# Gated linear unit by halves, S5 units one at a time with their sums in PSUM, on an 8-core decoder block

**Profiler page.** How to read it: one execution, slowest core, us unless ns; L and a number is a source line. 1 busy time by engine, 2 the same in 40 slices (tenths; PEclk the granted TensorE clock), 3 DMA queues, 4 the chain that set the end, 5 groups by cost and what they waited for, 6 DMA issues and landing times.

```text
span 2590.7 us, 43621 instructions; the slowest of 8 cores (2578.3 to 2590.7 us)
## 1 busy us (share of the span) xinstructions
PE 2208.8 (85%) x14948; PEld 1033.4 (40%) x14948; DVE 1479.2 (57%) x2166; ACT 784.8 (30%) x1178; POOL 955.0 (37%) x968
## 2 busy tenths in 40 slices
PE   1001989899989999899989999999989998999987
PEld 0000444444444444444444444444444444444443
DVE  5501757375656657374656657375656657465653
ACT  1000441135213441135313441145213441234213
POOL 3000514255053614254063614264154615164153
PEclk6555999899989999899989999899989999899989
DMA  9996323273415523272315523262316422251312
GB/s 122 130 121 179 114 82 107 74 244 74 135 38 188 187 82 106 80 239 74 135 39 194 180 82 107 89 229 73 139 47 196 166 89 99 92 194 41 131 49 91
DMA packets 81685, 313.27 MB, mean 121 GB/s; under 512 B 9728, under 2 KB 9728, under 8 KB 80896
## 3 DMA queue, kind: packets, MB, share of 16 engines
q1 hardware_dynamic: 51264, 186.71, 21.7%
q10 hardware_dynamic: 28800, 104.87, 12.9%
q0 software_dynamic: 1408, 18.91, 6.6%
HBM read 295.74 MB, written 52.46 MB: 134 GB/s over the span
## 4 chain that ended last, share of the span: by engine, by line
PE 70%; DVE 9%; issue 5%; DMA 5%; POOL 5%; another core or an unknown queue 4%; ACTq 1%; ACT 1%; POOLq 0%; DVEq 0%; SPq 0%
PE ps L271 40%; PE ps L277 9%; PE ps L351 7%; PE ps L440 7%; DVE s5b L847 5%; PE ps L303 2%; PE ps L309 2%; DMA xin<-x 2%; POOL s5b L1022 2%; DMA y<-xin 2%; PE ps L287 1%; PE ps L294 1%; POOL hsh L1036 1%; ACTq L449 1%
## 5 line engine op out<-in xcount | busy, mean ns | idle before, releaser
L271 PE MATMUL ps<-xnT,ring 128*128 128x512 bf16 x5120 | 1163.3, 382 | 180.1 <-DVE xnT L810 149.7
L271 PEld LDWEIGHTS ps<-xnT,ring 128*128 128x128 bf16 x5120 | 496.1, 98 | 770.2 <-issue 200.3
L533 ACT ACTIVATE gate<-ps 128x512 bf16<-128x512 f32 x384 | 228.4, 597 | 672.4 <-PE ps L271 659.1
L1022 POOL TENSOR_TENSOR s5b<-s5b,EC 128x1024 f32<-128x1024 f32 x64 | 164.4, 2568 | 623.9 <-DVE s5b L847 623.9
L847 DVE TENSOR_TENSOR_SCAN s5b<-RHO,carry,s5b 128x128 f32<-128x128 f32 x512 | 321.8, 699 | 11.1 <-DVE s5b L838 11.1
L351 PE MATMUL ps<-wvo,xnT 128*128 128x512 bf16 x1024 | 236.2, 385 | 17.2 <-ACT vn L573 17.2
L271 PE MATMUL ps<-gusz,ring 128*128 128x512 bf16 x1024 | 232.8, 379 | 13.0 <-DVE gusz L861 12.8
L440 PE MATMUL ps<-wvo,vn 128*128 128x512 bf16 x1024 | 222.3, 379 | 0.0
L810 DVE SCALAR_TENSOR_TENSOR xnT<-s5b,gn,rs_bc 128x1024 bf16<-128x1024 f32 x64 | 117.9, 1864 | 138.8 <-DMA rs_bc<-rsd 127.1
L894 DVE BATCH_NORM_STATS2 bn<-ps 128x6 f32<-128x512 f32 x64 | 44.7, 699 | 229.3 <-ACT ps L566 229.3
L942 DVE SCALAR_TENSOR_TENSOR tq<-gq,ps 128x512 bf16<-128x512 bf16 x64 | 44.0, 688 | 217.1 <-ACT gq L533 214.3
(11 more groups left out here) (115 smaller groups left out, 2363.1 us busy)
## 6 DMA issues: line engine op xcount, KB each, us to landing
ring<-wsc SPq DMA_DIRECT2D x224, 512.0 KB, 3.9
xin<-x ACTq DMA_DIRECT2D x128, 512.0 KB, 5.9
s5b<-xT ACTq DMA_DIRECT2D x64, 512.0 KB, 5.3
wvo<-wsc SPq DMA_DIRECT2D x64, 512.0 KB, 7.5
y<-xin SPq DMA_DIRECT2D x64, 512.0 KB, 4.9
wsc<-wblk POOLq DMA_DIRECT2D x36, 512.0 KB, 87.2
rs_bc<-rsd ACTq DMA_DIRECT2D x8, 512.0 KB, 7.0
gate<-par SPq DMA_DIRECT2D x1, 550.0 KB, 5.1
```

What stands on the lines that cost most here:

```text
L271: ins = pe.matmul(bank(bk), lhsT=w[:, 256 * k + o:256 * k + o + 128], rhs=rhs[:, k, 512 * h:512 * h + 512], start=(k == 0), stop=(k == 7))
L533: act.activation(out=out, in_=bank(bk), func=func, scale=scale).then_inc(kind_act, 1)
L1022: pool.tensor_tensor(out=a, in0=b, in1=ecb, op=ALU.mult).then_inc(pool_u1, 1)
```

**Starting point.**

| what | value |
|---|---|
| median of 3 runs | 2608.49 us (2607.7 to 2873.47) |
| the profiled execution, its own time | 2592.25 us |
| its span, slowest core (core 3) | 2590.7 us |
| spans of all cores | 2578.3 to 2590.7 us |
| PE busy in the span | 2208.8 us (85%) |
| DVE, ACT, POOL busy | 1479.2, 784.8, 955.0 us |

**Task.**

```python
xn = rmsnorm(h, norm_gain[l])
proj = jnp.einsum('bsd,dc->bsc', xn, w_in[l])
u_a, v_a, z_a, x_b, z_b, g_a, g_b = jnp.split(proj, SPLITS, axis=-1)
y_a = gmlp_spatial_gating(jax.nn.gelu(u_a), jax.nn.gelu(v_a), ...)
y_a = jnp.einsum('bsc,cd->bsd', y_a * jax.nn.silu(z_a), w_a_down[l])
y_b = s5_scan(x_b, ...)                 # h_t = Abar h_{t-1} + Bbar u_t;  y_t = Re(C h_t) + D u_t
glu_p, glu_q = jnp.split(jnp.einsum('bsc,ce->bse', jax.nn.gelu(y_b), w_glu[l]), 2, axis=-1)
y_b = glu_p * jax.nn.sigmoid(glu_q)
y_b = jnp.einsum('bsc,cd->bsd', y_b * jax.nn.silu(z_b), w_b_down[l])
merged = jax.nn.sigmoid(g_a) * y_a + jax.nn.sigmoid(g_b) * y_b
h = h + jnp.einsum('bsd,de->bse', merged, w_out[l])
return rmsnorm(h, final_gain)
```

**Modification.**

- The S5 units are worked one by one. `unit(u)` on DVE multiplies the input by ES into one `s5b` buffer, then multiplies it by EC in place in PSUM, adds and subtracts in place in PSUM, and scans from PSUM into the same `s5b` buffer. Units take `s5b` buffers 0 to 2 in turn; buffer 3 is POOL's own. PSUM is free for the next `states` only when its units are scanned.
- `states(0)` goes behind ZA tile 0 (it was 1), `states(1)` behind tile 9 (it was 7). Units 4 to 7 follow `ad` 1, 2, 3 and 4 on DVE.
- MID: the half-0 tiles of `ad` 0 and 1 come first, then `s5_out(0)`, then the half-1 tiles; `states(3)` moves two tiles forward.
- The four GLU units of half 0 stand ahead of `s5_out(1)`, gates `gb` 3 and the four units of half 1 behind it. A `bd` tile of half 0 waits for the 4 products of its half, one of half 1 for all 8.
- ACT issues loads 2, 3 and 4 behind ZA tiles 5, 7 and 9. POOL does `stats_finish` behind the fourth layer norm.

The diff, cut to its core:

```diff
-END = [("gb", 3), ("bd", 0), ("bd", 1), ("gb", 4), ("bd", 2), ("gb", 5), ("bd", 3), ("bd", 4), ("gb", 6), ("bd", 5), ("gb", 7), ("bd", 6), ("bd", 7)]
...
+    ("bd", 0, 0), ("bd", 1, 0), ("bd", 2, 0), ("gb", 4, 0), ("bd", 0, 1), ("bd", 1, 1), ("gb", 4, 1), ("bd", 2, 1), ("gb", 5, 0), ("gb", 5, 1),
...
+NTH = {"ga": {}, "ad": {}, "gb": {}, "bd": {}}
+for kind_, ct_, h_, _ in MID + [("gb", 3, 0, 0), ("gb", 3, 1, 1)] + END:
+    NTH[kind_][ct_, h_] = len(NTH[kind_]) + 1
...
         if blk < GL:
             return pe_mid["gb"], 16 * st + 4 * (blk - GB) + 4
         if blk < BD:
-            return pe_gp, 8 * st + 4 * (blk - GL) + 4
+            return pe_gp, 8 * st + 2 * (blk - GL) + 6
...
+    def unit_in(u):
+        return ps[:, 2048:4096].rearrange("p (s g r c) -> p s g r c", s=4, g=2, r=2)[:, :, u % 2, :, :]
+
+    def unit_buf(u):
+        return s5b[:, u % 3, :].rearrange("p (s r c) -> p s r c", s=4, r=2)
+
+    turn = s5b[:, 3, :].rearrange("p (s r c) -> p s r c", s=4, r=2)
...
-                if i == 1:
+                if i == 0:
                     pe.wait_ge(dve_xb, 8 * st + 8)
                     states(0)
-                if i == 7:
-                    pe.wait_ge(dve_rot, 8 * st + 2)
+                if i == 9:
+                    pe.wait_ge(dve_scan, 8 * st + 2)
                     states(1)
...
+            last = {}
+            for m, (kind, ct, h, bk) in enumerate(MID):
+                if m < 4:
+                    pe.wait_ge(act_vn, 8 * st + 7 + m // 2)
+                else:
+                    pe.wait_ge(*mid_free(st, *last[bk]))
+                last[bk] = (kind, ct, h, bk)
+                if kind == "ad":
+                    pe.wait_ge(dve_sp, 16 * st + 8 * h + 8)
+                tile({"ga": GA, "ad": AD, "gb": GB}[kind], ct, h, gusz if kind == "ad" else xnT, bk).then_inc(pe_mid[kind], 1)
+
...
-                if p == 4:
+                        pe.wait_ge(dve_sp, 16 * st + 5 + hd)
+                    spatial(1, hd, 4 + hd % 4)
+                if m == 9:
+                    pe.wait_ge(dve_sp, 16 * st + 16)
                     s5_out(0)
-                if p == 5:
+                if m == 11:
                     pe.wait_ge(act_y, 8 * st + 4)
                     states(2)
-                if p == 11:
-                    pe.wait_ge(dve_rot, 8 * st + 6)
+                if m == 21:
+                    pe.wait_ge(dve_scan, 8 * st + 6)
                     states(3)
...
+            def glu(g, bq, free_q, free_p):
+                ct, h = g % 4, g // 4
+                w = block(GL + ct // 2)
+                pe.wait_ge(*free_q)
+                tile4(w, 128 * (ct % 2), ub_t, h, bq)
+                pe.wait_ge(*free_p)
+                tile4(w, 256 + 128 * (ct % 2), ub_t, h, bq + 1).then_inc(pe_gp, 1)
...
+            glu(0, 0, mid_free(st, *last[0]), mid_free(st, *last[1]))
+            glu(1, 2, mid_free(st, *last[2]), mid_free(st, *last[3]))
+            glu(2, 0, (act_gq, 8 * st + 1), (dve_gp, 8 * st + 1))
+            glu(3, 2, (act_gq, 8 * st + 2), (dve_gp, 8 * st + 2))
             s5_out(1)
-
+            pe.wait_ge(act_gq, 8 * st + 3)
+            tile(GB, 3, 0, xnT, 0).then_inc(pe_mid["gb"], 1)
+            pe.wait_ge(dve_gp, 8 * st + 3)
+            tile(GB, 3, 1, xnT, 1).then_inc(pe_mid["gb"], 1)
+            pe.wait_ge(act_y, 8 * st + 8)
+            glu(4, 2, (act_gq, 8 * st + 4), (dve_gp, 8 * st + 4))
+            glu(5, 4, (act_y, 8 * st + 8), (act_y, 8 * st + 8))
+            glu(6, 6, (act_y, 8 * st + 8), (act_y, 8 * st + 8))
+            glu(7, 0, (act_gb, 16 * st + 7), (act_gb, 16 * st + 8))
+
...
-                if nxt and i < 3:
-                    stats_load(st + 1, 2 + i)
+                if nxt and i in (5, 7, 9):
+                    stats_load(st + 1, (i - 1) // 2)
...
+            for g in range(4):
+                glu_tanh(g, 2 * (g % 2))
+            y_evict(1)
...
+            for h in range(2):
+                gate_evict("gb", 3, h, h)
+            for g in range(4, 8):
+                glu_tanh(g, (2, 4, 6, 0)[g - 4])
...
+            def unit(u):
                 G = u % 4
-                S4 = ps[:, 2048:4096].rearrange("p (s g r c) -> p s g r c", s=4, g=2, r=2)[:, :, G % 2, :, :]
-                a, b = unit_bufs(u)
+                n = 8 * st + u
+                a, b = unit_in(u), unit_buf(u)
                 ecb, esb = unit_rot(G)
                 dve.wait_ge(pe_ws, 4 * st + u // 2 + 1)
-                if u < 2:
+                if u < 3:
                     dve.wait_ge(dve_xn, 8 * st + 8)
-                if st or u >= 2:
-                    dve.wait_ge(pool_h, 8 * st + u - 1)
-                dve.tensor_tensor(out=a, in0=S4, in1=ecb, op=ALU.mult)
-                dve.tensor_tensor(out=b, in0=S4, in1=esb, op=ALU.mult).then_inc(dve_rot, 1)
-
-            def scan(u):
-                G = u % 4
-                n = 8 * st + u
-                a, b = unit_bufs(u)
-                dve.wait_ge(dve_rot, n + 1)
+                else:
+                    dve.wait_ge(pool_h, n - 2)
+                dve.tensor_tensor(out=b, in0=a, in1=esb, op=ALU.mult).then_inc(dve_rot, 1)
+                dve.wait_ge(dve_rot, 2 * n + 1)
+                dve.tensor_tensor(out=a, in0=a, in1=ecb, op=ALU.mult).then_inc(dve_rot, 1)
+                dve.wait_ge(dve_rot, 2 * n + 2)
...
-            rotate(0)
-            rotate(1)
-            scan(0)
-            scan(1)
-            rotate(2)
-            rotate(3)
-            scan(2)
-            scan(3)
+            for u in range(4):
+                unit(u)
...
+                                             in1=bank(bk), op0=ALU.add, op1=ALU.mult).then_inc(dve_ad, 1)
+                    if h == 1 and 1 <= ct < 5:
+                        unit(3 + ct)
+
...
             pool.wait_ge(dve_scan, n + 1)
+            if n:
+                pool.wait_ge(pool_h, n)
+            if u == 0:
+                pool.wait_ge(dve_xn, 8 * st + 8)
...
-            if st + 1 < nst:
-                stats_finish(st + 1)
             for i in range(8):
+                if i == 4 and st + 1 < nst:
+                    stats_finish(st + 1)
...
-                h, ct = g % 4 // 2, 2 * (g // 4) + g % 2
+                h, ct = g // 4, g % 4
```

More of the change, by code:

```diff
@@ L186, in n_out, with mid_free @@
         return 16 * (st * R_PASS[res_buf(C)] + 1 + C // NX)
-    def mid_free(kind, st, ct, h):
-        n = 16 * st + 2 * ct + h + 1
-        return {"ga": act_ga, "gb": act_gb, "ad": dve_ad, "bd": dve_bd1}[kind], n
+    def mid_free(st, kind, ct, h, _):
+        return {"ga": act_ga, "gb": act_gb, "ad": dve_ad, "bd": dve_bd1}[kind], 16 * st + NTH[kind][ct, h]
     ringf = ring[:].rearrange("p r c -> p (r c)").bitcast(F32)
@@ L365, in pe_program @@
                         spatial(0, hd, 6 + hd % 2)
[L367 to L371, removed]
-                    else:
[L373 to L387, removed]
-                if p == 4:
@@ new lines, in pe_program @@
+            pe.wait_ge(act_y, 8 * st + 8)
[3 more added lines that the diff above has]
+            glu(7, 0, (act_gb, 16 * st + 7), (act_gb, 16 * st + 8))
+            for e, (kind, ct, h, bk) in enumerate(END):
+                if e < 8:
+                    pe.wait_ge(*((dve_gp if e % 2 else act_gq), 8 * st + 5 + e // 2))
+                else:
+                    pe.wait_ge(*mid_free(st, *END[e - 8]))
+                if kind == "gb":
+                    tile(GB, ct, h, xnT, bk).then_inc(pe_mid["gb"], 1)
+                else:
+                    pe.wait_ge(pool_gm, 8 * st + 4 * h + 4)
+                    tile4(block(BD + ct // 4), 128 * (ct % 4), szb, h, bk).then_inc(pe_mid["bd"], 1)
@@ L599, in y_evict @@
                                    func=AF.Gelu_apprx_tanh).then_inc(act_y, 1)
-            for p, (kind, ct) in enumerate(MID):
+            for m, (kind, ct, h, bk) in enumerate(MID):
                 if kind != "ad":
-                    for h in range(2):
-                        gate_evict(kind, ct, h, 2 * ((p + 1) % 2) + h)
-                if p == 4:
+                    gate_evict(kind, ct, h, bk)
+                if m == 11:
                     y_evict(0)
@@ L608, in act_program, with glu_tanh @@
                         res_load(st, C)
-            y_evict(1)
-            for g in range(8):
+            def glu_tanh(g, bk):
                 if g >= 2:
@@ L910, in dve_program, with glu_gate @@
             dve.wait_ge(pe_sp, 16 * st + 16)
[L911 to L915 removed]
+            for m, (kind, ct, h, bk) in enumerate(MID):
+                if kind == "ad":
+                    n = 16 * st + NTH["ad"][ct, h]
                     dve.wait_ge(pe_mid["ad"], n)
[L917 removed]
+                    dve.wait_ge(act_ga, 16 * st + NTH["ga"][ct, h])
                     dve.scalar_tensor_tensor(out=yag[:, ct, 512 * h:512 * h + 512], in0=gate[:, 2 * (ct % 4) + h, :], scalar=1.0,
[L919 to L935 removed]
+                                             in1=bank(bk), op0=ALU.add, op1=ALU.mult).then_inc(dve_ad, 1)
```

(4 more changed lines are left out.)

133 lines of the change are left out of this document (42 added, 91 removed), and 2 rows, old and new, of the table END.

**Effect.** The kernel now needs 6.6% less time.

The changed kernel takes 2435.93 us, the median of three runs (2435.56 to 2438.11), where the kernel before took 2608.49. The ratio of the two is 0.934, with a 95% interval of 0.932 to 0.937: 6.6% faster. The forecast was 2459 us, with a range from 2432 to 2530. Some series hold single disturbed executions, which ratios leave out, so a ratio is the number to go by. The ratio of 0.934 also holds how slow the kernel before was in this one series, 2608 us; against the 2595.0 and 2603.6 us that it took in the later series, 2435.93 is 0.939 and 0.936 of it.

What follows compares the result with a forecast made beforehand. PE's single chain of 8 stages, work plus waits, was taken as the bound. Span 2590.7 − 178 removed + 29 added = 2441.7 us, 2443.3 with the 1.55 around it, raised 0.63% to 2459; range 2432 to 2530.

Steps and rivals of the forecast that it cites:

- The wait at the S5 output: PE's wait for POOL ahead of the second S5 output would go, 67.0 us, plus 40 us of low clock.
- the margin of 13.6 us: POOL would finish unit 7 13.6 us before PE comes to the second S5 output.
- two covers: Ahead of the second S5 output: 6.9 us of GLU stands in between, and unit 7 is scanned earlier.
- The ZA waits: PE's waits for ACT's evictions in ZA would go, 27.8 us, plus about 8 us of slow tiles.
- The V waits: PE's waits for ACT in V, caused by POOL, would go: 17.2 us, plus about 5 us of slow clock.
- The mixing wait: PE's wait for causal mixing ahead of the second ad tile would go, 12.8 us.
- 29 us of stalls: Added PE waits for DVE: two MID stalls, 3.4 us a stage, and 0.2 a stage in the first half.
- From the span to the median: Whole kernel: forecast raised by 0.63%, as the median before stood above its profiled execution, 2443.3 to 2459 us.
- B: Rival, DVE's scans: reading PSUM costs each scan 0.1 us, 32 us in all, 2491 us; chance 0.10.
- C: Rival, DVE's units: POOL holds up scans from PSUM too, 223 us, 2683 us, slower than before; chance 0.06.
- D: Rival, ZA: PE's waits stay because stores sharing DMA engines with weight loads land later, 36 us, 2495 us; chance 0.08.
- a mean scan of 0.39 us: Sign in the changed profile: DVE's scans average near 0.39 us, before 0.70, though POOL is busy.

Runs made afterwards that it cites:

- e4_late_units: Kernel after, with units 6 and 7 scanned behind ad 4 and ad 6, not behind ad 3 and ad 4, GLU still split; 2420.1 us, ratio 0.932.

**Why the prediction was right, and where it was off.**

*The wait at the S5 output, 67.0 us and its clock, 40.* Right, and the margin of 13.6 us came out to the tenth. The reason given was two covers; the table shows that each is enough alone, which the prediction didn't say. The clock's 5.0 us a stage came out near it: 5.1 are left beside the wait when it is put back, and 4.7 of them can be seen. The price of the late unit was read as a matter of its place alone: I had missed that in MID, too, DVE was held up by POOL (2.83 for a difference, 4.97 for scans), and that the undisturbed scans would have halved this wait by themselves.

*The ZA waits, 27.8 and 8.* The waits right (28.2 when put back), the slow tiles too small: 14.8. The last load was to wait a little still; it is issued at 1098.77, 32.5 us behind the start of XB, and waits for nothing. The larger flaw is that the term stood in the sum as if it were its own. It pays only because POOL is early: alone it brought nothing.

*The V waits, 17.2 and 5.* Right that they come from POOL and go. Of the two reasons given, the earlier units and `stats_finish` out of the way, only the first did anything here; the second was worth 0 in the changed kernel and 26 us in a kernel where POOL was late. The term of 22 us was what V waited while ZA held PE back; once ZA was free it would have been 49 us and its clock.

*The mixing wait, 12.8.* Gone from the trace, and still there in the three experiments on the order of before (12.5 to 12.9). Its edit was not tried by itself, so that the order of the tiles is the cause is argued and not shown.

*Added: 29 us of stalls.* The place, the cause and the number (two a stage) right; the size 20.7, since a unit is 7.13 us and not 7.5. Over half of the difference is the price of writing PSUM, 0.01 to 0.02 us an instruction where I took 0.07 to 0.08 from a group of another operation and another type; the rest is that DVE's waits on itself between the products were shorter than 0.17. At `states(1)` there is no stall. That they keep the clock was right.

*From the span to the median.* The span came out at 2436.5 against 2441.7 foreseen, 5 us. That is a net figure, and in part luck: the stalls were 8 us shorter than foreseen and the slow ZA tiles 7 us dearer, while the first XB starts 2 us later (253.3 against 251.4) and stage 6 lost 4 us to the clock (last section); some 4 us more stay unplaced. The 16 us that I added last, the 0.63% by which the median of before stood above its profiled execution, were the mis-sized term, and most of the distance between 2459 and 2436. The changed kernel's median (2435.93) lies under its profiled execution (2438.11), and in the later series the median of before was 2595.0 to 2603.6. So the kernel before does at times run that far above its fastest executions, but the excess did not carry over to the changed kernel, and nothing in the working said that it would.

*B, a dearer scan from PSUM*, fell: 8 scans take 3.08 us from PSUM, 3.12 from SBUF. The Trainium skill (VectorE: DVE Perf Modes, section on the TRN2 errata) has a larger fixed part for PSUM, 120 cycles against 58; the runs show none of it, and the measurement decides.

*C, POOL holding up the scans*, fell: the scans take 3.08 us beside POOL's products. That it is the place of the sums that spares them was shown by moving them back: 2504 us, not the 2683 that I had for C, as the scans of unit 1 lost 2.7 us and not 5.85. What the prediction left out is the other direction: POOL too was held up, 9.43 us for a unit and not 7.80. The Trainium skill (SBUF — State Buffer, section Who interferes with whom) has DVE contend with a GpSimd instruction that reads SBUF when both of DVE's inputs are in SBUF, and not with one of them elsewhere; the two kinds of scan agree with it, 3.08 and 5.86.

*D, ZA waits that stay*, fell. One sign that I named was badly put: a mean scan of 0.39 us. Scans overlap, so the group's mean is 0.458 although one follows the other by 0.375; the 3.08 us for eight is the reading that says it.

**What to carry to other kernels.**

Terms of a sum that sit behind one another on the same engine don't add by themselves: the ZA term was worth 0 or 43 us, and the statistics 26 or 0, by whether POOL was already early. Ask of each wait removed which other engine is due next, and by how much it is late. Where VectorE and GpSimd work at the same time, see whether one input of VectorE's long instructions can stay in PSUM; here that was the largest single part. And stalls such as the two of 1.3 us, which cost only their own length, can be had back by cutting the work between two evictions, without taking the work away.

**What the hardware showed that was not expected.**

A low clock without a wait that explains it. In stage 6 of the changed kernel's profile, on cores 2 and 3 alone, in the middle of the first S5 output and behind 0.47 us of idle time (0.74 on core 2):

```profile
2012.42 0.34 PE L317 MATMUL ps<-ub,Kc 32*32 32x256 bf16 x8 [0.47 <-issue]
2012.70 1.03 PE L323 MATMUL ps<-hsh,VV 128*32 128x128 bf16 x32
...
2015.82 5.47 PE L285 MATMUL ps<-gusz,ring 128*128 128x512 bf16 x16
```

The windows on core 3, with the columns of those above:

```profile
2005.00:2012.00 7.00, 6.95 (x129) 3.56 (x127) 4.23 (x7) 0.60 (x1) 0.00 (x0) 1.00 0.22 77
2012.00:2022.00 10.00, 9.58 (x160) 4.80 (x164) 1.23 (x2) 2.06 (x4) 0.00 (x0) 0.66 0.50 156
```

Stage 6 lasts 273.5 us there and not 269.5, and core 3 is the slowest of the eight. In stages 3 and 4 of the same core the granted clock was 1.00 throughout, behind stalls of 1.33 us too, and on the other six cores it was 1.00 in these ten us. The idle time alone isn't the reason. Core 0 has the same gap at the same place, and what follows takes its usual 0.63:

```profile
2009.30 0.34 PE L317 MATMUL ps<-ub,Kc 32*32 32x256 bf16 x8 [0.48 <-issue]
2009.57 0.63 PE L323 MATMUL ps<-hsh,VV 128*32 128x128 bf16 x32
```

It isn't one event either: on core 1 of `e4_late_units` the clock falls in stage 6 behind a gap of 0.46 us at this place (the 10 us from 2000 have 0.83). Why the clock fell on some cores and not on others isn't shown by any run; it stays open.

The contention goes both ways, and unevenly. In the kernel before, the eight scans beside GpSimd's unit went from 3.11 to 8.96 us, and the product that GpSimd had begun ahead of them took 3.24 us where the next unit's took 2.35; the whole unit took 9.43 and not 7.80.
